# The first block up to the gate as one program for each engine, with a state-space mixer in blocks of four steps

**Profile.** How to read it: one execution, slowest core, us unless ns; L and a number is a source line. 1 busy time by engine, 2 the same in 40 slices (tenths; PEclk the granted TensorE clock), 3 DMA queues, 4 the chain that set the end, 5 groups by cost and what they waited for, 6 DMA issues and landing times. The chain is left out here.

```text
span 4017.9 us, 56123 instructions
## 1 busy us (share of the span) xinstructions
PE 3696.4 (92%) x22960; PEld 3258.2 (81%) x22960; DVE 2577.3 (64%) x3741; ACT 1700.6 (42%) x2223; POOL 335.2 (8%) x345
## 2 busy tenths in 40 slices
PE   6782479999999989999999999998999999999997
PEld 6751148898989979899888888888989978888886
DVE  4437875665666665555677576766655577577676
ACT  3220024443444443444455453544444455454453
POOL 1006740000000021100100000001100010000001
PEclk8855689999999999999999999999999999999999
DMA  4300004455555545433355555553533445555554
GB/s 157 116 26 7 0 22 145 160 187 185 185 181 188 184 148 185 168 134 137 137 189 189 189 186 192 190 189 131 196 139 127 158 142 183 188 189 180 189 182 143
DMA packets 90063, 614.92 MB, mean 153 GB/s; under 512 B 9936, under 2 KB 12496, under 8 KB 32336
## 3 DMA queue, kind: packets, MB, share of 16 engines
q1 hardware_dynamic: 89808, 611.34, 42.5%
HBM read 609.21 MB, written 2.10 MB: 152 GB/s over the span
## 5 line engine op out<-in xcount | busy, mean ns | idle before, releaser
L2221 DVE TENSOR_TENSOR wlo<-raw,whi 128x2048 fp32r<-128x2048 f32 (+3 forms) x422 | 924.4, 2190 | 299.0 <-ACT whi L2042 299.0
L1769 PE MATMUL gemm<-x_pair,whi 128*128 128x512 f32 x2816 | 996.2, 398 | 17.0 <-DVE x_pair L2386 13.3
L2042 ACT CAST whi<-raw 128x2048 fp32r<-128x2048 f32 (+3 forms) x422 | 767.1, 1820 | 272.6 <-DMA raw<-in_stream_dram 272.6
L1770 PE MATMUL gemm<-x_pair,wlo 128*128 128x256 f32 x2816 | 791.2, 281 | 0.0
L1769 PEld LDWEIGHTS gemm<-x_pair,whi 128*128 128x128 f32 x2816 | 529.6, 188 | 144.5 <-issue 10.9
L1770 PEld LDWEIGHTS gemm<-x_pair,wlo 128*128 128x128 f32 x2816 | 534.2, 190 | 0.6
L1769 PE MATMUL gemm<-f_pair,whi 128*128 128x512 f32 x1408 | 494.3, 396 | 0.0
L1445 DVE TENSOR_TENSOR wlo<-raw,whi 128x2048 fp32r<-128x2048 f32 (+2 forms) x154 | 341.6, 2218 | 92.4 <-ACT whi L1351 92.0
L1770 PE MATMUL gemm<-f_pair,wlo 128*128 128x256 f32 x1408 | 395.0, 281 | 0.0
L1351 ACT CAST whi<-raw 128x2048 fp32r<-128x2048 f32 (+2 forms) x154 | 283.7, 1844 | 99.3 <-DMA raw<-in_stream_dram 95.4
L1769 PEld LDWEIGHTS gemm<-f_pair,whi 128*128 128x128 f32 x1408 | 264.1, 188 | 63.0 <-DVE wlo L2221 0.2
(11 more groups left out here) (449 smaller groups left out, 7361.6 us busy)
## 6 DMA issues: line engine op xcount, KB each, us to landing
raw<-in_stream_dram SPq DMA_DIRECT2D x446, 1024.0 KB, 4.8
raw<-in_stream_dram SPq DMA_DIRECT2D x96, 896.0 KB, 4.5
raw<-in_stream_dram SPq DMA_DIRECT2D x32, 768.0 KB, 4.1
raw<-in_stream_dram SPq DMA_DIRECT2D x16, 960.0 KB, 4.6
raw<-in_stream_dram SPq DMA_DIRECT2D x4, 952.0 KB, 4.6
xT<-in_hT_dram SPq DMA_DIRECT2D x1, 2176.0 KB, 8.9
out_dram<-xT SPq DMA_DIRECT2D x4, 512.0 KB, 2.9
const<-in_const_dram SPq DMA_DIRECT2D x1, 1504.0 KB, 6.4
```

Of the source, the lines that this page charges most:

```text
L1769: pe.matmul(both, whi[:, slot(n), k * P:k * P + P], pairs[:, :, c, :], start=(k == 0), stop=False, skip_group_check=True)
L1770: return pe.matmul(bank(use)[:, 0:T2], wlo[:, slot(n), k * P:k * P + P], pairs[:, 0, c, :], start=False, stop=(k == nk - 1), skip_group_ch ...
L2042: act.copy(whi[:, slot(n), 0:wide], raw[:, slot(n), 0:wide]).then_inc(w_hi, 1)
L2221: dve.tensor_tensor(wlo[:, slot(n), 0:wide], raw[:, slot(n), 0:wide], whi[:, slot(n), 0:wide].bitcast(F32), ALU.subtract).then_inc(w_lo, 1)
```

**Starting point.**

- median of 3 runs: 4025.0 us (4022.11 to 4025.07)
- profiled execution: 4019.7 us, span 4017.9 us
- TensorE (PE) busy: 3696.4 us, 92%
- VectorE (DVE) busy: 2577.3 us, 64%
- ScalarE (ACT) busy: 1700.6 us, 42%
- GpSimd (POOL) busy: 335.2 us, 8%

**Reference program.**

```python
xn = rmsnorm(h, mix_norm); z = xn @ w_in              # 272 x 2048
u, q_a, kv_a, k_pe = split(z)                         # 1024, 512, 256, 64
# state-space mixer: 64 groups of 16 channels, 64 complex states each
lam_bar = exp(lam * dt); b_bar = ((lam_bar - 1) / lam) * b
s[t] = lam_bar * s[t-1] + b_bar @ u[t]                # 272 steps
y = real(c @ s) + d_skip * u; g = gelu(y)
ya = g * sigmoid(g @ w_glu + b_glu)
# attention: 8 heads, chunked mask
q = rmsnorm(q_a) @ w_q_b; k, v = split(rmsnorm(kv_a) @ w_kv_b)
q_pe, k_pe = rotary(q_pe), rotary(k_pe)
yb = softmax(mask(q @ k.T + q_pe @ k_pe.T) * scale) @ v
h = h + concat(rmsnorm(ya), rmsnorm(yb)) @ w_out; h = h + conv_ffn(rmsnorm(h))
```

**Modification.** All phases up to the gate become one phase with one program for each engine, in which the mixer's work stands as `side(n)` behind weight tile n. The mixer no longer goes step by step. It takes blocks of four steps: 68 block states are scanned, with `wbt` feeding a block's four inputs into its state and `wc` reading four outputs from the state ahead of the block; what four steps give each other inside a block, and the skip term, stands in a tap matrix `tz`. All is done in eight chunks of four pairs. TensorE transposes the inputs to blocks and the outputs back. The rotation table has 68 columns and takes the place of the residual `xT`, which is loaded a second time after its last use. The norms are deferred: x times gain is split at once, and the reciprocal root multiplies the product. Six of the gelus move from the gate into the sides. The phases named above are removed with their helpers. The core of the diff:

```diff
+                b.issued = NB + RAW
+                sp.wait_ge(bparted, 8)
+                sp.wait_ge(parts, 8)
+                sp.dma_start(xT[:, :, :], ins["hT"].rearrange("p (c t) -> p c t", c=DC)).then_inc(reloaded, 16)
+                sp.wait_ge(reloaded, 16)
...
+                def decay_of(c):
+                    if c >= 1:
+                        pool.wait_ge(scan, 2 * c)
+                    else:
+                        pool.wait_ge(mag_done, 4)
+                    pool.tensor_scalar(dec[:, :, 1:J1], mags[:, 3, pair(c)].unsqueeze(2).to_broadcast([P, 4, J1 - 1]), 1.0, None,
+                                       ALU.mult).then_inc(dec_done, 1)
...
+                def back(c):
+                    cos, sin = tab[:, 0, pair(c), :], tab[:, 1, pair(c), :]
+                    vr, vi = scanned[:, 0, :, :], scanned[:, 1, :, :]
+                    pool.wait_ge(scan, 2 * c + 2)
+                    for k, (x, y) in enumerate(((vr, cos), (vi, sin), (vr, sin), (vi, cos))):
+                        m = pool.tensor_tensor(back_[:, k, :, :], x, y, ALU.mult)
+                    m.then_inc(bparted, 1)
+                    pool.wait_ge(bparted, c + 1)
+                    if c >= 2:
+                        pool.wait_ge(read, c - 1)
+                    pool.tensor_tensor(xs[:, c % 2, 0, :, 1:J1 + 1], back_[:, 0, :, :], back_[:, 1, :, :], ALU.subtract)
+                    pool.tensor_tensor(xs[:, c % 2, 1, :, 1:J1 + 1], back_[:, 2, :, :], back_[:, 3, :, :], ALU.add).then_inc(x_done, 1)
...
+                    if c < 7:
+                        decay_of(c + 1)
+                        c_powers(c + 1)
...
+            @ph.block.tensor
+            def _(pe):
+                def step3(out, lh, ll, rh, rl, start, stop):
+                    pe.matmul(out, lh, rh, start=start, stop=False)
+                    pe.matmul(out, lh, rl, start=False, stop=False)
+                    return pe.matmul(out, ll, rh, start=False, stop=stop)
+                def in_step(n, c):
+                    at = slice(c * P, c * P + P)
+                    return step3(bank(USE0["in", n])[:, 0:T1], whi[:, slot(n), at], wlo[:, slot(n), at], xh[:, c, :], xl[:, c, :],
+                                 c == 0, c == DC - 1)
...
+                def taps(c):
+                    pe.wait_ge(b_done, 2 * c + 2)
+                    pe.wait_ge(c_neg, 1)
+                    if c >= 2:
+                        pe.wait_ge(vp_kept, c - 1)
+                    if c >= 1:
+                        pe.wait_ge(t_done, c)
+                    for q in range(4):
+                        for part in range(2):
+                            m = pe.matmul(A[2][:, 16 * q:16 * q + 16], wpre[:, part, q, :], craw[:, part, 4 * c + q, :],
+                                          start=(part == 0), stop=(part == 1))
+                    m.then_inc(e_made, 1)
...
+                def turn_b(c):
+                    if c == 0:
+                        pe.wait_ge(rooted, 1)
+                    else:
+                        pe.wait_ge(parts, c)
+                    for part in range(2):
+                        for q in range(4):
+                            m = pe.transpose(A[part][:, q * P:q * P + P], wpre[:, part, q, :], ident(128))
+                        m.then_inc(b_turned, 1)
...
+                def shift(c):
+                    pe.wait_ge(e_kept, c + 1)
+                    for s in range(4):
+                        lhs = cst("shift", 384)[:, s * P:s * P + P] if s < 3 else ident(128)
+                        m = pe.matmul(A[2][:, 64 + 64 * s:128 + 64 * s], lhs, taps_[:, :], start=True, stop=True)
+                    m.then_inc(shifted, 1)
...
+                def turn_u(c):
+                    pe.wait_ge(bank_free, USE0["in", c] + 1)
+                    if c >= 2:
+                        pe.wait_ge(y_done, c - 1)
+                    for s in range(4):
+                        m = pe.transpose(A[3][0:J1, (3 - s) * P:(4 - s) * P], u1[:, c, s:T1:4], ident(128))
+                    m.then_inc(v_turned, 1)
...
+                def turn_v(c):
+                    pe.wait_ge(v_kept, c + 1)
+                    for q in range(4):
+                        m = pe.transpose(A[3][:, q * J1:q * J1 + J1], vt[0:J1, 2 * q:2 * q + 2, :, :].rearrange("p g k c -> p (g k c)"),
+                                         ident(J1))
+                    m.then_inc(ub_turned, 1)
...
+                def readout(c):
+                    pe.wait_ge(x_done, c + 1)
+                    pe.wait_ge(c_done, 2 * c + 2)
+                    pe.wait_ge(t_done, min(c + 2, 8))
+                    if c >= 1:
+                        pe.wait_ge(vp_kept, c)
+                    if c == 7:
+                        pe.wait_ge(bank_free, UB)
+                    out = (G if c == 7 else A)[2]
+                    for q in range(4):
+                        at = slice(q * P, q * P + P)
+                        pe.matmul(out[0:J1, at], xs[:, c % 2, 0, q, 0:J1], wc[:, c % 2, 0, q, :], start=True, stop=False)
+                        pe.matmul(out[0:J1, at], xs[:, c % 2, 1, q, 0:J1], wc[:, c % 2, 1, q, :], start=False, stop=False)
+                        m = pe.matmul(out[0:J1, at], ub[c % 2][:, q * J1:q * J1 + J1], tz[:, c % 2, q, :], start=False, stop=True)
+                    m.then_inc(read, 1)
...
+                def feed(c):
+                    pe.wait_ge(ub_kept, c + 1)
+                    pe.wait_ge(b_kept, 2 * c + 2)
+                    for part in range(2):
+                        for q in range(4):
+                            m = pe.matmul(A[part][:, q * J1:q * J1 + J1], wbt[:, part, q, :], ub[c % 2][:, q * J1:q * J1 + J1],
+                                          start=True, stop=True)
+                    m.then_inc(fed, 1)
...
+                def turn_y(c):
+                    pe.wait_ge(vp_kept, c + 1)
+                    if c >= 6:
+                        pe.wait_ge(bank_free, UB)
+                    if c == 7:
+                        pe.wait_ge(y_copied, 1)
+                    out = (G if c >= 6 else A)[3]
+                    for s in range(4):
+                        m = pe.transpose(out[:, s * J1:s * J1 + J1], vp[0:J1, s, :], ident(J1))
+                    m.then_inc(y_turned, 1)
...
+                def side(n):
+                    c, odd = divmod(n - S0, 2)
+                    if odd:
+                        if 0 <= c < 8:
+                            turn_v(c)
+                        if 0 <= c - 1 < 8:
+                            readout(c - 1)
+                        if 0 <= c < 8:
+                            feed(c)
+                    else:
+                        if 0 <= c - 2 < 8:
+                            turn_y(c - 2)
+                        if 0 <= c < 8:
+                            taps(c)
+                            turn_b(c)
+                            shift(c)
+                            turn_u(c)
...
+                for n in range(2, 15):
+                    pe.wait_ge(w_lo, n + 1)
+                    if USE0["in", n] >= 4:
+                        pe.wait_ge(bank_free, USE0["in", n] - 3)
+                    for c in range(DC):
+                        m = in_step(n, c)
+                    m.then_inc(w_used, 1)
...
+                    side(n)
...
+                    if s in LATE:
+                        side(20 + LATE.index(s))
...
+                def b_powers(c):
+                    wide = lambda f: f.unsqueeze(3).to_broadcast([P, 4, 4, 16])
+                    over = lambda f: f.unsqueeze(2).to_broadcast([P, 4, 4, 16])
+                    br, bi = over(braw[:, 0, pair(c), :]), over(braw[:, 1, pair(c), :])
+                    pr, pi = wide(pwb[:, 0, pair(c), :]), wide(pwb[:, 1, pair(c), :])
+                    if c == 0:
+                        dve.wait_ge(s5_rest, 48)
+                        dve.wait_ge(zeroed, 4)
+                        dve.wait_ge(powers, 6)
+                    else:
+                        dve.wait_ge(b_turned, 2 * c)
+                        dve.wait_ge(e_made, c)
+                    for part, (x, y, op) in enumerate(((br, bi, ALU.subtract), (bi, br, ALU.add))):
+                        dve.tensor_tensor(tb_[:, 0, :, :, :], x, pr, ALU.mult)
+                        dve.tensor_tensor(tb_[:, 1, :, :, :], y, pi, ALU.mult).then_inc(b_part, 1)
+                        dve.wait_ge(b_part, 2 * c + part + 1)
+                        for g in range(2):
+                            m = dve.tensor_tensor(wpre[half(g), part, :, half(g)],
+                                                  tb_[half(g), 0, :, :, :].rearrange("p q k c -> p q (k c)"),
+                                                  tb_[half(g), 1, :, :, :].rearrange("p q k c -> p q (k c)"), op)
+                        m.then_inc(b_done, 1)
+                        dve.wait_ge(b_done, 2 * c + part + 1)
...
+                def keep_taps(c):
+                    dve.wait_ge(e_made, c + 1)
+                    if c >= 1:
```

(290 more changed lines are left out.)

1046 lines of the change are left out of this document (436 added, 610 removed).

**Outcome.** Change in run time: -4.6%.

The changed kernel took 3836.27 us (median of 4 runs, 3830.9 to 3845.82) beside 4023.56 us for the kernel before on the same chip: a ratio of 0.9537, 95% interval 0.9514 to 0.9561, about 187 us less. The profiled execution took 3841.49 us, its span 3839.7 us. The forecast was 3800 us with a range of 3740 to 3865.

What follows compares the result with a forecast made beforehand. TensorE was taken as the new path up to the gate: 30 + 109 (18 more tiles) + 87 + 15 (norms, rope, latents) + 79 + 35 = 355 us, saving 218 plus 5 for gelus from 4025: about 3802; predicted 3800, range 3740 to 3865.

Steps and rivals of the forecast that it cites:

- That the mixer would not vanish: First block up to the gate: the mixer adds about 52 small TensorE instructions for each of eight chunks, 87 us.
- The stalls: TensorE waiting for VectorE's states, factors and tile splits: some 4 us for each of 16 sides, say 35 us after overlap.
- Attention: Attention ahead of the gate, 210 to 288 us before, TensorE-bound at granted clock 0.50: 79 us as before.
- The sum: All terms of the new front up to the gate: together 355 us instead of 573, so 218 us go.
- the first two tiles: Start of the projection: about 30 us until the first two weight tiles are through.
- the side work: The mixer's small TensorE instructions behind the projection tiles: 87 us on the path.
- The 5 us for the gelus: At the gate: six gelus leave it, which saves about 5 us more.
- The strongest other way: In-order sides wait out each chunk's whole chain, some 30 us: 240 us more, 4040 us; slower had chance 0.02.

**Why the prediction was right, and where its terms were off.**

**The cause of the outcome.** The forecast was 3800 us and the kernel took 3836.27 us, inside the range. It is faster because a state-space mixer that stood alone on the path now runs in pieces (sides) behind weight tiles, with a quarter of the steps. The measure is the first write of the gate's input, the end of the stretch that was changed. Leaving the mixer out moved it from 574.94 to 296.98 us in the kernel before, and only from 382.72 to 216.03 us in the changed one: the mixer's price on the path fell from 278 to 167 us, which is 111 of the 192 us by which the gate moved. How much of the 111 us comes from the shorter scan and how much from the place behind the tiles was not separated. The other 81 us are what fusing the remaining phases gave: without the mixer in either, the old phases reached the gate at 296.98 us and the fused program at 216.03 us.

**That the mixer would not vanish** was right. The forecast put about 87 us of TensorE work for it on the path, 52 small instructions of 0.21 us for each of eight chunks, and stalls beside that. When one chunk's input factors served all eight, so that TensorE no longer waited for them, a chunk and its two tiles took 20.95 us at full clock; two tiles alone are 12.1 us at the 6.05 us rhythm of the projection, so a chunk costs TensorE about 8.9 us, 71 us for eight and 0.17 us for an instruction. The estimate was too high because it halved the length of one transpose at half clock, 0.424 us; these instructions overlap, and the same row of the kernel before has 3.7 us for 16, 0.23 us each at half clock.

**The stalls** were the right mechanism and somewhat too small. The forecast said that VectorE's 8 us of states and factors would meet a TensorE that comes back after one tile, and put 35 us on the waits. In the trace VectorE needed 10 us (188.50 to 198.47), and the waits for the input factors add up to 21.8 us. The prediction had no term for what they do to the clock: a chunk's granted clock was 0.86, a mix of the 2.4 and the 1.2 GHz level (1.00 from 180 us until the wait of 3.71 us, 0.50 behind it), and 1.00 when TensorE no longer had to wait. Without these waits the gate came 43.7 us earlier, 36 us of it in the first five steps from chunk to chunk.

VectorE's part grew too: the same product of 256 elements took 0.43 us with GpSimd idle, and 0.86 us while GpSimd worked on the rotation back. The Trainium skill says in "SBUF — State Buffer", section "Who interferes with whom", that a VectorE instruction with two SBUF inputs contends with a GpSimd instruction that reads SBUF; the two durations agree, as do rotated sums that took 0.958 us beside GpSimd in the kernel before and 0.442 us away from it now. A chunk's input factors took 6.36 us beside GpSimd (192.11 to 198.47) and, at 1.65 us for each half away from it, would take 3.3 us. By this estimate the overlap with GpSimd makes up about 3 of the 3.71 us that TensorE waits; no run tested it.

**The missing term** was the start. The forecast let the sides begin when the tiles allow it. In the trace, tiles 2 to 4 and the waits among and behind them last from 40 to 85 us, where 18 us of TensorE work stand: VectorE and GpSimd build the rotation table, in instructions of up to 3.9 us, and TensorE waits 16.55 us for a negation that GpSimd does behind the table. Without the table's steps the kernel took 3820.39 us and the gate came 22.8 us earlier.

**Attention** was forecast at 79 us, as before, and this was too much. It was also a misreading of the kernel before, whose TensorE worked on attention until 294.53 us, 85 us in all; the forecast ended it at 288 us, at a VectorE row. From its first softmax to the gate attention now took 58 us with three sides in it, and 49 us in the changed kernel without the mixer. In the kernel before, its granted clock was 0.50 throughout, and TensorE had waited 3.25 and 2.25 us at the two barriers right ahead of it. In the changed kernel TensorE waited 1.67 us ahead of it; the clock was 0.50 from 324 to 340 us, rose in the middle of the last chunk's readout, which stands between attention's units at 342 us, and stayed at 1.00 after. In the changed kernel without the mixer TensorE was busy for 15.2 of the 17 us ahead, and the clock was at 0.99 through attention. No run isolates what lifts the clock there. The Trainium skill says in "TensorE: Matmul & The Clock Gate", section "What's actually happening", that the default state is throttled and that activity releases the throttle. The chunk that lost its wait agrees. The old attention does not by itself: its TensorE records cover 80 of 80 us, and the clock stayed at 0.50.

**The sum.** The gate was expected at about 355 us, and came at 382.72. Measured against the forecast's terms, the first two tiles took 10 us more (40 instead of 30), the table 23 us that had no term, waits and clock 9 us more (43.7 instead of 35); attention took 21 us less (58 instead of 79) and the side work 16 us less (71 instead of 87). Together these make about 5 us, so some 23 us of the lateness of 28 lie elsewhere. No run isolates them; the timeline places them. About 4 us lie at the start, where the first side began at 85.06 us and the forecast's terms give 48; one piece is TensorE's wait for the split of a tile, 7.37 us, of which 4.82 us stayed without the table. About 19 us lie between the first side and attention, where TensorE's waits other than those for input factors add up to 16 us, 9.7 us of them one wait for VectorE between the up-projections (6.4 us of this one went with the input factors, and so stand in the 43.7 us too). The 5 us for the gelus did not come: from the gate's first write to the first write of the next stage's input, behind the output projection, it was 60.27 us before and 60.49 us now. That the time fell into the range is so in part luck: some 42 us too little and some 37 us too much among the terms cancelled.

**The strongest other way**, that the in-order sides wait out the whole chain of states, rotation back and readout, did not come: the readout of a chunk lies one side later, the trace shows no such wait on TensorE, and the one that stayed was 3.7 us a chunk.

**What to carry to other kernels.**

Work that is moved behind a busy engine costs its own instructions there, the waits that its handshakes leave, and the clock that those waits can take; here a wait of 3.7 us cost 7.85 us a chunk. Look for what has to be complete before the first piece can start, since a setup that was a phase of its own turns into a late start. And leave a stage out of both kernels to see what it costs the path in each: that parts the gain of a large rewrite better than its busy times do.

**What the runs showed that was not expected.**

A feed-forward stage that no change touched runs at one of two paces, both with the granted clock at full. In the profiled execution of the kernel before, the 128x512 matmuls of the second block's first feed-forward stage were 391 ns long; in that of the changed kernel the same group was 399 ns:

```profile
L1769 PE MATMUL gemm<-f_pair,whi 128*128 128x512 f32 x480 | 166.5, 391 | 0.0
...
L1817 PE MATMUL gemm<-f_pair,whi 128*128 128x512 f32 x480 | 169.7, 399 | 0.0
```

Over a stage of some 600 us this is about 12 us, most of the 14 us between the 192 us gained at the gate and the 178.2 us by which the two profiled spans differ. Which stage has the shorter pace, if any, changes from kernel to kernel: with the mixer left out of the old kernel the first stage had it (394 ns), with the mixer left out of the changed kernel the second stage. The times of single kernels lie in two groups about as far apart (4019.42 to 4025.07 and 4032.71 to 4034.38 us before; 3830.9 to 3831.05 and 3841.49 to 3845.82 us after). That these groups are the two paces is likely but not shown, as only one execution of each kernel was traced; what sets the pace stays open. It is why the experiments are read by the time of the gate first.
